# A router product in high and low float32r parts, and two weight landings in another region

### What does this kernel compute?

```python
# S = 1024 tokens, D = 1024, E = 16 experts, all float32
x  = x + mixed @ w_out                     # 1024x1024 @ 1024x1024
hn = rms_norm(x, norm2_g)
logits   = hn @ w_router                   # 1024x1024 @ 1024x16
affinity = softmax(logits, axis=-1)
gate, idx = top_k(affinity.T, 128)         # per expert
# each expert: hn[idx] -> silu(x @ w_gate) * (x @ w_up) @ w_down, times gate, added to x at idx
```

### What was edited?

The normalised, turned tile is split into a high part in float32r (`m_hTh`, the copy by ScalarE) and a low part (`m_hTl`, a subtraction by VectorE, two of 128x512 per tile). The router's weights are split once into high and low parts that lie side by side (`m_wr2`). The product becomes 16 float32r matmuls of 32 columns per tile; a reduction adds the two halves of 16 columns into `m_lgs` in SBUF, from which the maximum and the exponential read. The fifth and sixth slot for the output weights lie in columns 1024 to 3071 of `early` and no longer in tensors of their own.

```diff
--- before.py
+++ after.py
@@ -978,14 +978,15 @@
         mh = [sb(f"m_mh{b}", [P, KD, P], F32R) for b in range(2)]
         ml = [sb(f"m_ml{b}", [P, KD, P], F32R) for b in range(2)]
         hn = keep["early"][:, 2 * D:4 * D].rearrange("p (b c) -> p b c", b=2)
-        hT = keep["early"][:, D:2 * D].rearrange("p (k c) -> p k c", c=P)
+        hTh, hTl = sb("m_hTh", [P, KD, P], F32R), sb("m_hTl", [P, KD, P], F32R)
+        wr2, lgs = sb("m_wr2", [P, KD, 2, E], F32R), sb("m_lgs", [P, E])
         nmax, den, rden = sb("m_nmax", [P, NT]), sb("m_den", [P, NT]), sb("m_rden", [P, NT])
         ex, aff = sb("m_ex", [P, E]), sb("m_aff", [P, E])
         ta = [ps(f"m_ta{b}", [P, 512]) for b in range(2)]
         tc = [ps(f"m_tc{b}", [P, 512]) for b in range(2)]
         acc = ps("m_acc", [P, 2, 512])
         lg, at = ps("m_lg", [P, 512]), ps("m_at", [P, 512])
-        powc = sem("m_powc")
+        powc, wr_ok, lo_c, lg_ok = sem("m_powc"), sem("m_wr_ok"), sem("m_lo_c"), sem("m_lg_ok")
         small_in, wo_in = keep["mix_small_in"], keep["wo_in"]
         x_in = [sem(f"m_x_in{t}") for t in range(NT)]
         x1_out = sem("m_x1_out")
@@ -1058,13 +1059,13 @@
                     act.wait_ge(turned_c, 2 * t + h + 1)
                     if t and h == 0:
                         act.wait_ge(logits, t)
-                    nc.scalar.copy(hT[:, 4 * h:4 * h + 4, :], tc[h][:].rearrange("p (k c) -> p k c", k=4)).then_inc(copied_c, 1)
+                    nc.scalar.copy(hTh[:, 4 * h:4 * h + 4, :], tc[h][:].rearrange("p (k c) -> p k c", k=4)).then_inc(copied_c, 1)
 
             def exponent(t):
                 act.wait_ge(maxed, t + 1)
                 if t:
                     act.wait_ge(aff_ok, t)
-                nc.scalar.activation(ex[:], lg[:, 0:E], ACT.Exp, bias=nmax[:, t:t + 1], accum_out=den[:, t:t + 1]).then_inc(exped, 1)
+                nc.scalar.activation(ex[:], lgs[:], ACT.Exp, bias=nmax[:, t:t + 1], accum_out=den[:, t:t + 1]).then_inc(exped, 1)
 
             squares(0)
             for k in range(KD):
@@ -1105,6 +1106,13 @@
                     nc.vector.tensor_tensor(ml[t % 2][:, k, :], ta[h][:].rearrange("p (k c) -> p k c", k=4),
                                             mh[t % 2][:, k, :].bitcast(F32), ALU.subtract).then_inc(lo_a, 1)
 
+            def low_c(t):
+                for h in range(2):
+                    dve.wait_ge(copied_c, 2 * t + h + 1)
+                    k = slice(4 * h, 4 * h + 4)
+                    nc.vector.tensor_tensor(hTl[:, k, :], tc[h][:].rearrange("p (k c) -> p k c", k=4), hTh[:, k, :].bitcast(F32),
+                                            ALU.subtract).then_inc(lo_c, 1)
+
             def add(t):
                 dve.wait_ge(x_in[t], 16)
                 for h in range(2):
@@ -1122,7 +1130,9 @@
             def route(t):
 
                 dve.wait_ge(logits, t + 1)
-                nc.vector.tensor_reduce(nmax[:, t:t + 1], lg[:, 0:E], AX, ALU.max, negate=True).then_inc(maxed, 1)
+                nc.vector.tensor_reduce(lgs[:], lg[:, 0:2 * E].rearrange("p (m e) -> p e m", m=2), AX, ALU.add).then_inc(lg_ok, 1)
+                dve.wait_ge(lg_ok, t + 1)
+                nc.vector.tensor_reduce(nmax[:, t:t + 1], lgs[:], AX, ALU.max, negate=True).then_inc(maxed, 1)
                 dve.wait_ge(exped, t + 1)
                 nc.vector.reciprocal(rden[:, t:t + 1], den[:, t:t + 1]).then_inc(recip, 1)
                 dve.wait_ge(recip, t + 1)
@@ -1138,6 +1148,9 @@
                                       at[0:E, 0:P].rearrange("e (r c) -> e r c", c=BC)).then_inc(affT_ok, 1)
 
             normalise(0)
+            nc.vector.tensor_copy(wr2[:, :, 0, :], wr[:]).then_inc(wr_ok, 1)
+            dve.wait_ge(wr_ok, 1)
+            nc.vector.tensor_tensor(wr2[:, :, 1, :], wr[:], wr2[:, :, 0, :].bitcast(F32), ALU.subtract).then_inc(wr_ok, 1)
             for k in range(KD):
                 dve.wait_ge(wo_hi, k + 1)
                 nc.vector.scalar_tensor_tensor(out=wol[:, k, :], in0=wo32[k % WO_RING], scalar=go[:, k:k + 1],
@@ -1157,6 +1170,8 @@
                     add(0)
                 if t + 1 < NT:
                     normalise(t + 1)
+                if 2 <= t <= NT + 1:
+                    low_c(t - 2)
                 if t >= 3:
                     keep_affinities(t - 3)
                 if 2 <= t <= NT:
@@ -1206,18 +1221,22 @@
                 pe.wait_ge(hn_ok, t + 1)
                 for h in range(2):
                     if t:
-                        pe.wait_ge(copied_c, 2 * t + h - 1)
+                        pe.wait_ge(lo_c, 2 * t + h - 1)
                     for k in range(4):
                         c = (4 * h + k) * P
                         ins = nc.tensor.transpose(tc[h][:, k * P:(k + 1) * P], hn[:, t % 2, c:c + P], ident[:])
                     ins.then_inc(turned_c, 1)
 
             def route(t):
-                pe.wait_ge(copied_c, 2 * t + 2)
+                pe.wait_ge(lo_c, 2 * t + 2)
+                if t == 0:
+                    pe.wait_ge(wr_ok, 2)
                 if t:
-                    pe.wait_ge(exped, t)
+                    pe.wait_ge(lg_ok, t)
                 for k in range(KD):
-                    ins = nc.tensor.matmul(lg[:, 0:E], hT[:, k, :], wr[:, k, :], start=(k == 0), stop=(k == KD - 1))
+                    for m, x in enumerate((hTh, hTl)):
+                        ins = nc.tensor.matmul(lg[:, 0:2 * E], x[:, k, :], wr2[:, k].rearrange("p m e -> p (m e)"),
+                                               start=(k == 0 and m == 0), stop=(k == KD - 1 and m == 1))
                 ins.then_inc(logits, 1)
 
             def turn_affinities(t):
@@ -1635,7 +1654,7 @@
             sem = lambda name: front.enter_context(nc.semaphore(name))
             keep["go"] = sb("m_go", [P, KD])
             keep["shared"] = sb("shared", [P, 2 * NVAR * KW])
-            keep["wo32"] = [keep["shared"][:, k * D:(k + 1) * D] for k in range(4)] + [sb(f"m_wo32{k}", [P, D])[:] for k in range(WO_RING - 4)]
+            keep["wo32"] = [keep["shared"][:, k * D:(k + 1) * D] for k in range(4)] + [keep["early"][:, k * D:(k + 1) * D] for k in (1, 2)]
             keep["g2"], keep["wr"] = sb("m_g2", [P, D]), sb("m_wr", [P, KD, E])
             keep["mix_small_in"], keep["wo_in"] = sem("m_small_in"), [sem(f"m_wo_in{k}") for k in range(KD)]
             attend(nc, d, keep)
```

### What does the profiler show before the change?

How to read it: one execution, slowest core, us unless ns; L and a number is a source line. 1 busy time by engine, 2 the same in 40 slices (tenths; PEclk the granted TensorE clock), 3 DMA queues, 4 the chain that set the end, 5 groups by cost and what they waited for, 6 DMA issues and landing times.

```text
span 2271.7 us, 28497 instructions
## 1 busy us (share of the span) xinstructions
PE 2187.9 (96%) x11342; PEld 1867.3 (82%) x11342; DVE 1773.7 (78%) x1498; ACT 1441.6 (63%) x1337; POOL 292.7 (13%) x225
## 2 busy tenths in 40 slices
PE   8999899999992999999999999999999999999997
PEld 7888888888882888888888888888888888888886
DVE  4332779998436788888988888888888888888886
ACT  5222777676321676777767777676776767767674
POOL 2594650000003000000000000000000000000000
PEclk9999999999996999999999999999999999999999
DMA  6220330001328799999999999999999999999993
GB/s 162 80 61 12 81 86 37 1 1 33 125 70 317 268 377 359 406 358 378 379 356 406 358 383 373 354 407 357 390 369 353 407 356 391 372 349 405 358 393 102
DMA packets 174379, 615.04 MB, mean 271 GB/s; under 512 B 47912, under 2 KB 49064, under 8 KB 174120
## 3 DMA queue, kind: packets, MB, share of 16 engines
q1 hardware_dynamic: 169640, 596.45, 68.9%
q0 software_dynamic: 4608, 16.78, 2.8%
HBM read 594.31 MB, written 19.85 MB: 270 GB/s over the span
## 4 chain that ended last, share of the span: by engine, by line
PE 67%; DVE 2%; DMA 0%; issue 0%; POOL 0%; ACT 0%; DVEq 0%; POOLq 0%
PE e_acc L1600 65%; PE e_turn L1559 2%; PE e_turn L1552 1%; DVE e_idxs L1464 1%; DVE e_vals L1463 0%; DVE squares L1465 0%; DMA squares<-hn,e_idx 0%; POOL out L1406 0%; DVE e_xl L1483 0%; DVE squares L1503 0%; PE e_turn L1540 0%; ACT e_xh L1454 0%; DVE squares L1476 0%; PE e_turn L1532 0%; DVE squares L1472 0%
## 5 line engine op out<-in xcount | busy, mean ns | idle before, releaser
L1519 DVE TENSOR_TENSOR e_wl<-e_raw,e_wh 128x2816 fp32r<-128x2816 f32 (+1 forms) x414 | 1133.2, 2750 | 190.9 <-ACT e_wh L1441 186.7
L1441 ACT CAST e_wh<-e_raw 128x2816 fp32r<-128x2816 f32 (+1 forms) x432 | 991.0, 2299 | 286.4 <-PE e_acc L1600 276.3
L1600 PE MATMUL e_acc<-e_wh,e_xh 128*128 128x512 f32 (+1 forms) x1536 | 416.9, 379 | 0.7 <-DVE e_xl L1483 0.5
L1600 PE MATMUL e_acc<-e_wl,e_xh 128*128 128x512 f32 (+1 forms) x1536 | 411.1, 376 | 0.0
L1600 PE MATMUL e_acc<-e_wh,e_xl 128*128 128x512 f32 (+1 forms) x1536 | 410.0, 375 | 0.0
L1600 PEld LDWEIGHTS e_acc<-e_wh,e_xl 128*128 128x128 f32 x1536 | 282.6, 188 | 47.5
L1600 PEld LDWEIGHTS e_acc<-e_wh,e_xh 128*128 128x128 f32 x1536 | 275.6, 188 | 52.2 <-DVE e_wl L1519 9.2
L1600 PEld LDWEIGHTS e_acc<-e_wl,e_xh 128*128 128x128 f32 x1536 | 281.2, 188 | 44.8
L1406 POOL DMA_INDIRECT out<-squares,e_idx x16 | 55.6, 3478 | 1324.7 <-DVE squares L1503 1243.1
L1600 PE MATMUL e_acc<-e_wh,e_hh 128*128 128x512 f32 x704 | 224.4, 400 | 0.0
L1600 PE MATMUL e_acc<-e_wl,e_hh 128*128 128x512 f32 x704 | 218.1, 391 | 0.0
(11 more groups left out here) (184 smaller groups left out, 2572.9 us busy)
## 6 DMA issues: line engine op xcount, KB each, us to landing
e_raw<-in_w_gate SPq DMA_DIRECT2D x128, 1408.0 KB, 10.1
e_raw<-in_w_up SPq DMA_DIRECT2D x128, 1408.0 KB, 11.5
e_raw<-in_w_down SPq DMA_DIRECT2D x176, 1024.0 KB, 6.9
p_w<-in_w_in SPq DMA_DIRECT2D x32, 256.0 KB, 3.8
early<-in_x SPq DMA_DIRECT2D x8, 512.0 KB
a_vh<-vn SPq DMA_DIRECT2D x128, 32.0 KB
proj<-in_x SPq DMA_DIRECT2D x8, 512.0 KB
out<-proj SPq DMA_DIRECT2D x8, 512.0 KB
```

The source lines that it names most:

```text
L1441: nc.scalar.copy(slot(wh[m % SPLIT], n_of(m)), slot(raw[m % RING], n_of(m))).then_inc(hi_ok, 1)
L1519: nc.vector.tensor_tensor(slot(wl[m % SPLIT], n_of(m)), slot(raw[m % RING], n_of(m)), slot(wh[m % SPLIT], n_of(m)).bitcast(F32), ALU.subtr ...
L1600: ins = nc.tensor.matmul(a[:, c, 0:cw], x[:, kt, :], w[m % SPLIT][:, base + c0:base + c0 + cw], start=(start and s == 0), stop=(stop and s ...
```

### How fast was the old version?

| | |
|---|---|
| median of the runs | 2267.37 us |
| the profiled execution's own time | 2273.48 us |
| its span | 2271.7 us |
| TensorE busy | 96% of the span |
| VectorE busy | 78% |
| ScalarE busy | 63% |
| mean granted clock of TensorE | 0.986 |
| `mix`, from its first instruction to the search for tokens | 556.8 to 688.3 us |

### What happened to the run time?

Change in run time: +0.17%.

| | before | changed |
|---|---|---|
| median | 2269.49 us (22 runs) | 2272.07 us (22 runs) |
| ratio | | 1.0017, 95% interval 1.0010 to 1.0024 |
| profiled execution: own time | 2273.48 us | 2274.28 us |
| profiled execution: span | 2271.7 us | 2271.5 us |
| granted clock of TensorE | 0.986 | 0.984 |

The change made the kernel slower by 0.17%, 3.9 us by the ratio (2.3 to 5.4). The two spans don't show it: the stage began at 556.77 us before and at 554.32 us after, by what happened in the projection and attention stages. So the stages are compared by their own lengths. From the search's first step to the experts' first product it was 49.68 us before and 49.87 us after, and from there to the end 1533.7 and 1533.5 us. What can be seen lies in `mix`: 2.26 us.

What follows compares the result with a forecast made beforehand. The prediction took TensorE to set the pace in the output projection and router stage, so added VectorE work costs only at its ends: 0.5 + 0.7 + 0.2 = 1.4 us on 2267.4 gives 2268.8 us, range 2265 to 2272 us.

Steps and rivals of the forecast that it cites:

- within 0.2%: Whole kernel: time stays within 0.2% of before, chance 0.88; faster by over 0.2% had 0.07, slower 0.05.
- In the middle the added work on VectorE is free: Middle of the output projection and router stage: TensorE sets the pace, so VectorE's added 1.4 and 0.2 us per tile fit.
- The router product costs TensorE the same, 1.85 us: Each tile's router product: 16 instructions of 32 columns take 1.85 us, as 16 of 16 columns did before.
- the other way, 0.8 us back per tile: Router products: narrow float32r at half plain float32's cost, 6.4 us back over eight tiles, 2262.4 us; over 0.2% faster: 0.07.
- The landings in the other region cost nothing: Output weights' landings in the other region start and end as before.
- The start moves by 0.5 us: Stage start: two operations on the router's weights stand ahead of the output weights' low parts, moving the start by 0.5 us.
- The last product waits 0.7 us longer, the first low part hides beside the second copy: Stage end: the last tile's product waits for the second low part, 0.69 us, instead of the copy.
- The sum adds 0.2 us: Stage end: the maximum waits for the folding sum of the two halves, 0.2 us.
- 0.5 + 0.7 + 0.2 = 1.4 us: Whole change: start of the stage, last product's wait and folding sum together add 1.4 us to the kernel.

### Why was the prediction right in the middle and short at the end?

In short: the change makes the kernel slower, 2269.49 to 2272.07 us in the medians of 22 runs each, ratio 1.0017 (1.0010 to 1.0024). In the traces the stage with the router grew from 131.6 to 133.8 us, and the main cause is the last tile: its low parts put TensorE's last router product 0.84 us later, on top of 0.40 us from the start of the stage, and this moves most of the product behind the point at which the granted clock falls, for another 0.75 us. The clock fell there before the change too.

**The forecast of 2268.8 us, range 2265 to 2272 us, and "within 0.2%".** The change stayed within 0.2%, but the median lies 0.07 us above the range. Of the 3.3 us between forecast and median, 2.1 us are the kernel before, whose median of three runs was 2267.37 us and of 22 runs 2269.49; the other 1.2 us are the change, forecast at 1.4 us and 2.6 us between the medians. From the later median the same sum gives 2270.9 us, inside the range, so on which side of its edge the result fell was partly luck. The error in the mechanism is the one below.

**"In the middle the added work on VectorE is free": right.** From the first product of the stage to the second last router product the distance was 113.85 us before and 113.79 us after, though VectorE had 10.58 us of work in 20 instead of 8.00.

**"The router product costs TensorE the same, 1.85 us": right at the full clock.** Sixteen matmul instructions took 1.85 us with 16 columns of plain float32 and with 32 columns of float32r; the other way, 0.8 us back per tile, didn't happen. One matmul with its load goes every 0.11 us. For the last tile it did not hold, see below.

**"The landings in the other region cost nothing": right**, as far as the times can tell. With them alone the kernel took 2269.25 us, beside 2269.25 us of before, and the stage 131.64 us.

**"The start moves by 0.5 us": right**, 0.46 us at the first product and 0.40 us further on. With the split of the router's weights moved to GpSimd it was 0.21 us.

**"The last product waits 0.7 us longer, the first low part hides beside the second copy": nearly.** It was 0.84 us. The first low part begins when the first copy ends and takes longer than the second copy, so the two low parts run 1.29 us in a row behind a copy of 0.6 us, and end 0.84 us behind the two copies, which take 1.07 us together.

**"The sum adds 0.2 us": right**, 0.23 us.

**The step that failed is the sum itself, "0.5 + 0.7 + 0.2 = 1.4 us": it has no term for the product behind the wait.** It moved the last product and kept its length. But that product stood right where the granted clock falls: in the trace of before the clock was 0.84 over it and it took 2.24 us instead of 1.85. The fall came 128.5 us into the stage before, and 128.9 us in the changed kernel (128.75 in a second execution). The product, put 1.24 us later by the start and the wait, ran for the most part behind it, at 1.2 GHz: 2.99 us, and 3.14 us in the second execution. With ten filler transposes in the wait, the product started at the same point and took 1.96 us, as the clock fell only at 132.4 us; with the last tile's low part left out, it started 0.83 us sooner and took 1.96 us too, and the stage fell to 132.05 us. With only the weights' split moved to GpSimd, it started 0.24 us sooner and took 2.74 us. The Trainium skill, "TensorE: Matmul & The Clock Gate", What's actually happening, has the clock of TensorE held down by default and released by activity, and says of the release that its point varies from run to run. The traces show the same of the fall: it came at 129.0 us in the run with the landings alone and at 128.5 us in the trace of before, so the product of 16 matmuls took 1.96 and 2.24 us, though both started 127.0 us into the stage.

The sum as measured is 0.40 + 0.84 + 0.75 + 0.23 us (the third term is as uncertain as the moment of the fall: against the 1.96 us of the run with the landings alone it would be 1.03), and with the small rest behind it 2.26 us between the first traces of the two kernels, and 2.35 us between the second trace of the changed kernel and the one with the landings alone. That is at the lower end of the first comparison (2.3 to 5.4 us) and inside the second, in which the changed kernel was run again and gave 1.0006 (0.9997 to 1.0015, so up to 3.4 us). Whether something under 2 us more lies elsewhere in most executions, one profile each can't tell: the point where the stage begins moved between 552.1 and 556.8 us from kernel to kernel, and by 1.6 us between two executions of the same one. The gap between the search and the experts' first product is another such place: 49.7 to 49.9 us in both kernels' traces, but 50.2 to 51.6 us in four variants. What causes it was not tested.

### What carries over to other kernels?

In a pipelined stage that TensorE bounds, extra work on another engine is free in the middle as long as that engine has room (here VectorE went from 8.0 to 10.6 us in 20), and at both ends it is paid: count it once for the first tile and once for the last, along the chain there. Then look at the clock that is granted over what stands behind a lengthened wait: a last product that already straddles the clock's fall pays for being late twice. Ten filler transposes in the wait kept the clock here, but the time is won only if the next transfer is not what ends the wait behind, as it was in that run.

### What did the runs show of the hardware that was not expected?

With its own weight load each, a matmul of 16 columns in plain float32 and one of 32 columns in float32r both go every 0.11 us at 2.4 GHz, and the second also every 0.21 us at 1.2 GHz. A matmul of the source in plain float32 was two such instructions.

At the end of the stage the granted clock fell while or just as the last product ran: 128.5 and 129.0 us into the stage with 0.59 us of idle time on TensorE ahead of the product, and 128.75, 128.9 and 129.0 us with 1.17 us ahead of it, each behind an earlier wait of 0.4 us. With 0.34 us ahead of the product, which then started sooner, the clock fell at 130.5 us, and with filler in the wait at 132.3 and 132.4 us, behind the product in each case.

A normalisation on VectorE (two operations of 128x512) took 1.09 us in both traces in which GpSimd worked on SBUF beside it, and 0.88 us in those in which it didn't.
